# A two-layer transformer trunk with 64 experts: second tile of w_out in opposite half order, expert requests spread over the routing stage

## What was changed

- In `w_out`, tile 1 computes its column half 1 first and half 0 second, and inside half 0 it takes the input halves in the order 1, 0. Additions to `h`, the transposes and the router's logits of tile 1 follow that order (`HALF_AT`).
- The down matrix of expert 4 and the gate matrix of expert 5 are requested right behind experts 0 and 1; expert 3 and the gate matrix of expert 2 when the first half of tile 1 is done; the rest of 2 and 4 when `w_out` is done; up and down of 5 after `ga` 3.
- TensorE runs nine matmuls of 128x256 whose result nobody reads, ahead of its wait for the second tile's routing decision.
- ScalarE reads the first pair's offsets ahead of the `ga` copies.
- The two matmuls that make the rows of codes and shares (`rows`) run after `gate_up(0)`, and VectorE copies their result out after `swiglu(0)`; before, both stood ahead of them.

```diff
-    def load_expert(b, e, part):
+    def load_expert(b, e, part, which=(0, 1)):
 ...
     if b == 2:
+        load_expert(4, 4, "d")
+        load_expert(5, 5, "gu", (0,))
+        sp.wait_ge(S["wo_half"], 2)
+        load_expert(3, 3, "gu")
+        load_expert(3, 3, "d")
+        load_expert(2, 2, "gu", (0,))
         sp.wait_ge(S["g"], G_AT[("wo", 1)] + 1)
     if b == NSLOT - 1:
         sp.wait_ge(S["g"], G_AT[("ga", 3)] + 1)
-    for part in ("gu", "d"):
-        load_expert(b, b, part)
+    if b == 3:
+        continue
+    load_expert(b, b, "gu", (1,) if b in (2, 5) else (0, 1))
+    if b != 4:
+        load_expert(b, b, "d")
 ...
-    w_out_half(g, 1, 0, h_T_first).then_inc(S["wo_half"], 1)
+    w_out_half(g, 1, 1, h_T_first).then_inc(S["wo_half"], 1)
 ...
-    w_out_half(g, 1, 1, lambda: h_T(1, 0)).then_inc(S["g"], 1)
-    router_logits(r, 1, 0)
-    h_T(1, 1)
-    router_logits(r, 1, 1).then_inc(S["g"], 1)
+    w_out_half(g, 1, 0, lambda: h_T(1, 1), (1, 0)).then_inc(S["g"], 1)
+    router_logits(r, 1, 1)
+    h_T(1, 0)
+    router_logits(r, 1, 0).then_inc(S["g"], 1)
 ...
+    for _ in range(N_IDLE):                                  # N_IDLE = 9, T = 256
+        pe.matmul(psA[:, 0:T], ident, cst[:, 0:T], start=True, stop=True)
     pe.wait_ge(S["oh"], 2)
 ...
+    act.wait_ge(S["tab"], 1)
+    begin = [first_row(b) for b in range(2)]
     for i in range(4):
         g, _ = G_ready(act, ("ga", i))
 ...
     gate_up(2 * first)                                       # TensorE
+    if not first:
+        share_rows()
 ...
     swiglu(2 * first)                                        # VectorE
+    if not first:
+        rows_of_shares()
```

More of the change, by code:

```diff
@@ L42 @@
 NSLOT = 6
+N_IDLE = 9
 CODE = 512
@@ L164 @@
 ADDED = [sum(1 + i2 for _, _, i2 in MG[:k]) for k in range(len(MG))]
+HALF_AT = [(0, 1), (1, 0)]
 T_USE = ([("hn", t, g) for t in range(NT) for g in range(2)] + ["pe"] + [("src", i) for i in range(5)]
@@ L173 @@
          + [("m", t, g) for t in range(NT) for g in range(2)]
-         + [("hn2", t, g) for t in range(NT) for g in range(2)])
+         + [("hn2", t, HALF_AT[t][g]) for t in range(NT) for g in range(2)])
 T_AT = {n: i for i, n in enumerate(T_USE)}
@@ L617, in load_expert @@
                             sp.wait_ge(S["gu"], (b - back) // 2 + 1)
-                        for k, name in enumerate(("moe_w_gate", "moe_w_up")):
+                        for k in which:
+                            name = ("moe_w_gate", "moe_w_up")[k]
                             src = A[name][bass.ds(l, 1), bass.ds(e, 1)].rearrange("l e (p k) n -> (l e p) (k n)", k=KC)
@@ L971, in merged_T, with w_out_half @@
                         transposes(("m", t, q), [merged[:, t, k:D:KC] for k in range(4 * q, 4 * q + 4)])
-                def w_out_half(g, t, n, between=None):
-                    for half in range(2):
+                def w_out_half(g, t, n, between=None, halves=(0, 1)):
+                    for half in halves:
                         i = 2 * n + half
-                        if half and between:
+                        if half == halves[1] and between:
                             between()
@@ L983, in w_out_half @@
                                 m = pe.matmul(g[:, n, :], x[:, 4 * half + k, t * P:(t + 1) * P],
-                                              w[i][:, 512 * k:512 * (k + 1)], start=(half == part == k == 0),
-                                              stop=(half == 1 and part == 2 and k == 3))
+                                              w[i][:, 512 * k:512 * (k + 1)],
+                                              start=(half == halves[0] and part == k == 0),
+                                              stop=(half == halves[1] and part == 2 and k == 3))
                     return m
                 def h_T(t, q):
-                    pe.wait_ge(S["h"], 2 * t + q + 1)
+                    pe.wait_ge(S["h"], 2 * t + HALF_AT[t].index(q) + 1)
                     transposes(("hn2", t, q), [h[:, t, P * k:P * (k + 1)] for k in range(4 * q, 4 * q + 4)])
                 def router_logits(g, t, q):
-                    pe.wait_ge(S["hnt"], 4 + 2 * t + q + 1)
+                    i = HALF_AT[t].index(q)
+                    pe.wait_ge(S["hnt"], 4 + 2 * t + i + 1)
                     for k in range(4 * q, 4 * q + 4):
                         m = pe.matmul(g[:, t, 0:GROUPS + E], hnT[:, k, t * P:(t + 1) * P], wr[:, k, :],
-                                      start=(k == 0), stop=(k == KC - 1))
+                                      start=(i == 0 and k % 4 == 0), stop=(i == 1 and k % 4 == 3))
                     return m
@@ L1059, in tensor, with share_rows @@
                     m.then_inc(S["g"], 1)
[L1060 to L1064, removed]
+                def share_rows():
+                    pe.wait_ge(S["diag"], 1)
+                    g = G_use(pe, "rows")
+                    for n in range(2):
+                        m = pe.matmul(g[:, n, :], ones, diag[:, 512 * n:512 * n + 512], start=True, stop=True)
+                    m.then_inc(S["g"], 1)
                 def gate_up(n):
@@ L1099, in down @@
                     if not n:
-                        T_out_upto(pe, ("hn2", 1, 1))
+                        T_out_upto(pe, ("hn2", 1, 0))
                     if n >= 2:
@@ L1356, in scalar, with first_row @@
                         .then_inc(S["gather_hi"], 1)
+                def first_row(b):
+                    at_ = tab[0:1, b:b + 1] if b < E else tabx[0:1, 1, b - E:b - E + 1]
+                    return act.value_load(at_, min_val=0, max_val=PAIRS)
                 act.wait_ge(S["gexp_in"], 1)
@@ L1364, in scalar, with inputs_of @@
                         .then_inc(S["xs_a"], 1)
-                def inputs_of(n):
+                def inputs_of(n, rows=None):
                     if n >= 2:
@@ L1370, in inputs_of @@
                     for x in range(2):
-                        b = 2 * n + x
-                        at_ = tab[0:1, b:b + 1] if b < E else tabx[0:1, 1, b - E:b - E + 1]
-                        c = act.value_load(at_, min_val=0, max_val=PAIRS)
+                        c = rows[x] if rows else first_row(2 * n + x)
                         act.activation(xe[:, n % 2, x], xs[:, :, bass.ds(c, CAP)], ACT.Copy).then_inc(S["xe"], 1)
@@ L1397, in y_out, with experts @@
                         .then_inc(S["ya"], 1)
-                def experts(first, last):
-                    for n in range(2 * first, 2 * first + 2):
-                        inputs_of(n)
+                def experts(first, last, begin=None):
+                    inputs_of(2 * first, begin)
+                    inputs_of(2 * first + 1)
                     tanh_gate(2 * first)
@@ L1419, in experts @@
                             round_piece(1, l + 1)
-                act.wait_ge(S["tab"], 1)
                 act.wait_ge(S["pad"], 1)
@@ L1424, in scalar @@
                 G_out_upto(act, ("ga", 3))
-                experts(0, NQUAD)
+                experts(0, NQUAD, begin)
                 with overflow(act):
@@ L1788, in h_add @@
                     g, done = psG[:, G_AT[("wo", t)] % 2], S[f"ge{G_AT[('wo', t)] % 2}"]
-                    if n:
+                    second = HALF_AT[t].index(n)
+                    if second:
                         dve.wait_ge(S["g"], G_AT[("wo", t)] + 1)
@@ L1860, in vector @@
                     hT_out(0, q)
-                h_add(1, 0)
+                h_add(1, 1)
                 rest_of_rows(0)
@@ L1865, in vector @@
                 decide(0, logits)
+                hT_out(1, 1)
+                h_add(1, 0)
                 hT_out(1, 0)
-                h_add(1, 1)
-                hT_out(1, 1)
                 rstd_of(1)
@@ L1932, in vector, with rows_of_shares @@
                     rows_out(i)
[L1933 to L1937, removed]
+                def rows_of_shares():
+                    g, done = G_ready(dve, "rows")
+                    for k, v in enumerate((code1[:, :], code2[:, :], gain_a[:, :], gain_b)):
+                        m = dve.tensor_copy(v, g[:, k // 2, T * (k % 2):T * (k % 2 + 1)])
+                    m.then_inc(done, 1)
+                    dve.wait_ge(done, G_AT["rows"] // 2 + 1)
                 def share_of(q):
```

## What the kernel has to compute

```python
for l in range(DEPTH):                       # DEPTH = 2
    hn = rms_norm(h, attn_norm[l])
    ...                                      # four mixers, gates -> merged (256 x 1024)
    h = h + merged @ w_out[l]
    h = h + hier_moe(rms_norm(h, ffn_norm[l]), w_group, b_group, w_expert, b_expert,
                     moe_w_gate[l], moe_w_up[l], moe_w_down[l])

# hier_moe: top-1 of 8 groups, then top-2 of its 8 experts; for each taken (token, expert):
#   (silu(x @ w_gate[e]) * (x @ w_up[e])) @ w_down[e], added with the routing weight
```

## The kernel as it stood

| what | value |
|---|---|
| time, median of 3 runs | 1522.35 us (1521.11 to 1523.63) |
| profiled execution, its own time | 1521.7 us |
| span in the profile | 1519.9 us |
| busy share PE / DVE / ACT / POOL | 93% / 35% / 28% / 3% |
| mean DMA rate over the span | 322 GB/s |
| DMA rate while experts stream (page, slices 10 to 19) | 419 to 421 GB/s, one slice 395 before them |
| chain that ended last | PE 44%, SPq 41%, DMA 5%, DVE 5%, issue 2%, ACT 2% |

### Its profile

The page is one execution under the profiler, slowest core; times in us unless marked ns, Lnnn a source line. Parts: engine busy times, 40 slices in busy tenths (PEclk is TensorE's granted clock), DMA queues, the critical chain, the costliest instruction groups (busy, mean ns, idle before and its releaser), DMA issues.

```text
span 1519.9 us, 16932 instructions
## 1 busy us (share of the span) xinstructions
PE 1406.8 (93%) x6466; PEld 692.6 (46%) x6466; DVE 529.7 (35%) x988; ACT 425.9 (28%) x837; POOL 48.0 (3%) x46
## 2 busy tenths in 40 slices
PE   6999999899989989889999999998999988989886
PEld 6977776622222222222289777674222222222222
DVE  5646766711111111111267476665111111111112
ACT  4655553211111111111256456422111111111111
POOL 0100004000000000000000000220000000000000
PEclk9999999899999999999999999998999999999998
DMA  7545445799999999999945444549999999999993
GB/s 226 194 163 169 162 171 206 285 395 420 421 421 421 419 421 420 420 421 421 381 141 174 161 164 140 193 170 386 421 421 421 420 421 421 420 421 421 421 421 152
DMA packets 107945, 488.82 MB, mean 322 GB/s; under 512 B 14593, under 2 KB 35153, under 8 KB 58706
## 3 DMA queue, kind: packets, MB, share of 16 engines
q1 hardware_dynamic: 107858, 487.65, 80.3%
HBM read 486.57 MB, written 1.05 MB: 321 GB/s over the span
## 4 chain that ended last, share of the span: by engine, by line
PE 44%; SPq 41%; DMA 5%; DVE 5%; issue 2%; ACT 2%; ACTq 0%; DVEq 0%
SPq L620 27%; SPq L625 13%; PE psA L705 10%; PE psA L1080 8%; PE psG L705 7%; PE psG L931 4%; DMA ew<-in_moe_w_up 4%; PE psT L1113 3%; PE psG L983 3%; DMA ring<-in_w_in 2%; PE psG L1126 2%; DVE a_lo L1513 1%; ACT a_hi L1195 1%; PE psG L772 1%; PE psT L868 1%
## 5 line engine op out<-in xcount | busy, mean ns | idle before, releaser
L1080 PE MATMUL psA<-ew,xe 128*32 128x512 f32 x2048 | 476.4, 623 | 67.1 <-DMA ew<-in_moe_w_up 53.9
L1080 PEld LDWEIGHTS psA<-ew,xe 128*32 128x32 f32 x2048 | 138.7, 114 | 401.8 <-issue 397.7
L1113 PE MATMUL psT<-ew,ptb 128*32 128x512 f32 x1024 | 232.1, 595 | 2.5 <-ACT ptb L1386 2.5
L1955 DVE SCALAR_TENSOR_TENSOR ptb<-ptb,psA 64x256 f32<-64x256 f32 x64 | 26.8, 419 | 485.4 <-ACT ptb L1380 485.4
L1380 ACT ACTIVATE ptb<-psA 64x256 f32<-64x256 f32 x64 | 24.2, 378 | 440.3 <-PE psA L1080 440.3
L1967 DVE COPY ysb<-psT 64x512 f32<-64x512 f32 x64 | 44.1, 689 | 273.6 <-PE psT L1113 273.5
L1513 DVE TENSOR_TENSOR a_lo<-ring,a_hi 128x2048 fp32r<-128x2048 f32 (+2 forms) x56 | 120.6, 2165 | 53.3 <-ACT a_hi L1195 52.8
L1113 PEld LDWEIGHTS psT<-ew,ptb 128*32 128x32 f32 x1024 | 54.0, 109 | 164.5 <-issue 161.2
L1126 PE MATMUL psG<-ysb,share 128*128 128x512 f32 x256 | 125.8, 616 | 3.0 <-DVE ysb L1967 3.0
L1396 ACT ACTIVATE ysb<-psT 64x512 f32<-64x512 f32 x64 | 37.8, 591 | 314.0 <-PE psT L1113 314.0
L1195 ACT ACTIVATE a_hi<-ring 128x2048 fp32r<-128x2048 f32 (+2 forms) x56 | 100.7, 1809 | 23.2 <-DMA ring<-in_w_in 20.5
(11 more groups left out here) (288 smaller groups left out, 1294.4 us busy)
## 6 DMA issues: line engine op xcount, KB each, us to landing
ew<-in_moe_w_gate SPq DMA_DIRECT2D x128, 1024.0 KB, 26.1
ew<-in_moe_w_up SPq DMA_DIRECT2D x128, 1024.0 KB, 26.9
ew<-in_moe_w_down SPq DMA_DIRECT2D x128, 1024.0 KB, 26.7
ring<-in_w_gate SPq DMA_DIRECT2D x32, 1024.0 KB, 5.5
ring<-in_w_in SPq DMA_DIRECT2D x20, 884.0 KB, 4.9
ring<-in_w_branch SPq DMA_DIRECT2D x8, 1024.0 KB, 5.0
ring<-in_w_out SPq DMA_DIRECT2D x8, 1024.0 KB, 10.6
ring<-in_nsa_w_k SPq DMA_DIRECT2D x4, 1024.0 KB, 5.5
```

What stands on the lines that cost most here:

```text
L1080: m = pe.matmul(psA[lo:lo + CAP, :], xe[:, h, x, c, :], w[x][:, :, c, :], start=(c == 0), stop=(c == KC - 1))
L1113: m = pe.matmul(psY[lo:lo + CAP, f, :], hidT[:, h, j, CAP * x:CAP * (x + 1)], w[x][:, j, 512 * f:512 * f + 512], start=(j == 0), stop=(j = ...
```

## Timing with the edit

Change in run time: -0.35%.

The changed kernel takes 1516.52 us (median of 7 runs, 1514.85 to 1518.77), the kernel before 1521.87 us beside it (7 runs, 1518.30 to 1524.31). The ratio is 0.9965, 95% interval 0.9954 to 0.9976: 5.35 us faster by the medians. The forecast was 1520.0 us.

What follows compares the result with a forecast made beforehand. Experts stream at one steady DMA rate from about 310 us, so the layer's end moves with `gate_up(0)`. Gains of 1.1 us (layer 1), 0.8 us (layer 2) and 0.4 us (second copy) make 2.3 us: 1520.0 us, range 1517.2 to 1522.4.

Steps and rivals of the forecast that it cites:

- The early requests are given back: Expert requests, layer 1: they fill a DMA hole, but six slots fill sooner and DMA waits longer; no gain.
- the former hole: DMA at 265 to 275 us before the change: only 88 GB/s, against 319 GB/s in 305 to 315 us.
- VectorE's chain to the first write of `xs` keeps its length: Ahead of `gate_up(0)`: write starts at 294.66 us without idle time; faster TensorE gather waits, opposite half order changes nothing.
- 1.1 and 0.8 us behind the last gather: Layers 1 and 2: early offset reads remove most ScalarE idle time (1.17, 0.96 us) before first copy to `xe`.
- 0.4 us from the shorter second copy: Behind the last gather: some 0.4 us more gained from the shorter second copy.
- The spare matmuls overrun the second decision: Strongest slower case: at the lower clock they delay one-hot rows about 2 us per layer, 1524.5 us; slower 0.06.
- Only an earlier `gate_up(0)` counts: Expert stream: `gate_up(0)` frees the first slots, and the layer's end moves with that start and nothing in between.
- should buy nothing on this chain: Nine spare matmuls, VectorE's chain to `xs`: no gain, as a faster TensorE gather ends earlier and waits.

## Looking back

### Why the prediction missed: the end of the program was taken as fixed

The main cause of the 5.35 us is that TensorE's code behind the last skipped overflow block moved by 72 instructions. (The block is for an expert with more than 32 tokens; these data have none, and TensorE jumps over it once in each layer. `give_back` are the matmuls just ahead of it, which add the experts' outputs to the tokens; behind the last one only the final norm is left.) With nine matmuls put in each layer's skipped block of the kernel before, so that nothing more ran, the kernel took 1517.64 us against 1521.23 us (ratio 0.9978, 0.9968 to 0.9988), and the time from the last `give_back` to the end fell from 12.39 to 8.86 us. The second cause is the shorter passage from the last gather to `gate_up(0)`: the time from the first expert's request to the seventh's fell by 1.97 us over both layers. This is read from the stretches; the times alone do not separate it from the main cause.

- The early requests are given back, since there are only six slots: right. The whole change with the requests of before took 1516.17 us, against 1516.52 us with the early ones. DMA moved 421 GB/s in the former hole and 118 GB/s in the new one.
- VectorE's chain to the first write of `xs` keeps its length: right. It starts 44.20 us after the first expert request before (294.66 - 250.46) and 44.24 us after (295.34 - 251.10), though TensorE's granted clock in that stretch rose from 0.59 to 0.83.
- 1.1 and 0.8 us behind the last gather from the early offset reads, 0.4 us from the shorter second copy, 2.3 us in sum: right in kind and nearly in size. From the start of ScalarE's last write of `xs` to `gate_up(0)` it was 2.99 and 2.76 us before, 1.87 us in both layers after, 2.01 us in all. The idle time gave less than counted (0.77 and 0.56 us), the stretch from the first copy to `gate_up(0)` more (0.68 us in all).
- The spare matmuls overrun the second decision: did not happen. They end at 281.19 + 4.10 = 285.29 us, and TensorE still idles 0.46 us for that decision. (The 1524.5 us that the prediction gave for this case do not follow from its terms: 2 us in each layer on top of 1520.0 us are 1524.0 us.)
- "Only an earlier `gate_up(0)` counts", and the spare matmuls "should buy nothing on this chain": here it failed. The second half is true of that chain: in the kernel before with the spare matmuls alone the stretch to the seventh request stayed at 59.52 us. The first is not: that kernel took 1517.01 us against 1521.68 us. The sum had no term for the end of the program, where the trace of before already showed TensorE idle for 3.42 us with nothing that it waited for, on the chain that ended last. From the last `give_back` to the end it took 12.39 us before and 9.23 us after: the term left out measured 3.16 us.

Without the spare matmuls the change took 1521.35 us against 1521.68 us: its shorter routing was there (58.42 us in both layers), and the end was 1.69 us longer than before's.

Why the new position makes the wait short is not settled, but the traces hold more than the chain of waits. The views of DMA traffic from 1498 to 1516 us, 40 slices of 0.45 us, show two packets on the queue that carries instructions, before

```profile
GB/s 0 0 0 9 0 0 0 0 0 0 0 0 0 18 0 18 36 0 0 0 0 0 0 36 0 0 0 0 0 0 0 0 0 0 0 0 0 0 0 64
q8 instruction: 2, 0.03, 0.7%
```

and after

```profile
GB/s 0 0 0 9 0 0 0 0 0 0 0 0 0 0 18 18 0 0 36 0 0 0 0 0 0 36 0 0 0 0 0 0 0 264 410 410 82 273 419 400
q8 instruction: 2, 0.03, 0.7%
```

Each "36" is one of them, 16 KB. In the trace's records the second one runs from 1508.57 to 1509.53 us before, and TensorE goes on at 1510.93 us, 1.40 us behind it; in the change without the spare matmuls it goes on 1.46 us behind it. In the other six kernels measured, whose end is short (the whole change and five built to test it), TensorE goes on 0.64 to 1.09 us before the second packet starts. So the long wait outlasts a fetch of instructions that the short one does not wait for. That the queue is TensorE's is inferred from its 56 packets in the whole program (12,932 of the 16,932 instructions recorded before are TensorE's), and no run varied the fetch by itself. The only data that the two matmuls read from memory, the final norm's gain, is no rival: before, its load landed at 1499.98 us.

In the compiled program the code behind the last block begins at about instruction 15,308 of 15,330 before and 15,380 of 15,402 after; the six kernels with that code at the second place (one of them an instruction earlier) take 8.65 to 9.23 us from the last `give_back` to the end, the two at the first place (the kernel before and the change without the spare matmuls) 12.39 and 14.08 us, and no third place was tried. The like jump behind layer 1 moved as well, and TensorE's gap there did not shrink (0.93 us before, 1.70 us after); there TensorE goes on before the second packet starts in all eight kernels.

The Trainium skill, page "Runtime: NRT & Kernel Launch", section "Instruction fetch mechanics", says that "Branching breaks sequential prefetch" and that code outside what is held must then be fetched before the engine goes on. The trace agrees in that the 3.42 us stand right behind the jump, have no releaser and outlast a 16 KB packet of instructions; which of the two packets holds the code behind the jump, no run here shows.

### What to carry to other kernels

Read the "issue" gaps on the chain that ended last before pricing a change, above all those behind a jump: a block that is skipped can cost microseconds behind it, and any edit to that engine's program can move them. When a change adds instructions to an engine, run it once with the same instructions where they are never executed; a difference that stays comes from code position and not from the work. And before bytes are moved forward, ask how many buffers are left to take them: six full slots make an early request worthless.

### What the runs showed of the hardware

- Code position alone changed the time by 3.59 us. The gap behind the skipped block was 3.42 and 4.30 us in the two kernels whose code stands in the old place, 0.41 to 0.99 us in the six others, and the four matmul records behind it took 2.74 and 3.55 us against 1.99 us. In the first two TensorE went on 1.40 and 1.46 us after a second 16 KB packet of instructions had landed, in the six others before it started.
- Short idle stretches of TensorE are at times followed by the lower clock, and at times not: behind 2.02 us of idle time the granted clock was 0.57 and `gate_up` took 8.76 us, behind 2.10 us in the change without spare matmuls it took 7.06 us. Within one execution of the kernel before, two `gate_up` behind 2.02 us each took 7.06 us (at 1455.62 us) and 8.76 us (at 1470.56 us). This moves single executions by 1.70 us. The clock's two levels are 1.2 and 2.4 GHz.
- Thirty-six matmul records of 8 columns at the start of the program took 7.85 us, 218 ns each, and delayed the first expert request by 5.00 us.
